# PEER layer: 14 of 128 chunks of hidden activations computed ahead of the rounds, and another order of the splits

## The diff under test

Fourteen chunks (the fourth of each odd round from round 5 on, AHEAD) leave the rounds. Their U products are made behind the queries, in plain fp32 (16 matmuls of 320 columns in place of 48 fp32r ones), GELU is applied there, and the result is stored to HBM and loaded again in its round, where VectorE gates it. The prompt's normalisation comes after the retrieval of the first dense tile, and GpSimd no longer waits for it. Gains, staged scores and the pick table lie elsewhere. In the rounds ScalarE and VectorE split V earlier and U later; VectorE has a second order (DVE_AHEAD) for rounds with a chunk computed ahead, and the gathered rows are spread 7 to 6 over even and odd rounds.

```diff
...
 U_SLOTS = 3
+AHEAD = [ROUND * q + ROUND - 1 for q in range(1, NR, 2)][-14:]
+COMPUTED = [c for c in range(NK) if c not in AHEAD]
+AHEAD_SLOTS, GAINS_AHEAD = 3, len(AHEAD) - 3
 NH = 2
...
-DVE_ORDER = ("p 1 1 1 1 1 1 g0 1 l0 1 1 1 u3 g1 v0 l1 1 1 v1 g2 v2 l2 v3 u4 1 1 g3 1 l3 1 u5 1 1 u6 1 1 "
+DVE_ORDER = ("p 1 1 1 1 1 g0 1 l0 v0 1 v1 1 1 g1 v2 l1 u3 v3 1 1 g2 1 u4 l2 1 1 1 g3 1 l3 1 u5 1 1 u6 1 1 1 "
              "n 1 1 m a0 1 1 1 a1 *")
+DVE_AHEAD = ("p 1 1 1 1 1 g0 1 l0 v0 1 v1 1 g1 v2 l1 v3 1 g2 1 l2 g3 u3 l3 u4 1 1 1 u5 1 1 1 "
+             "n 1 1 m a0 1 1 1 a1 *")
...
         gates_g = gb[:, 2 * D - NG_S * NSLOT:2 * D].rearrange("p (t s) -> p t s", t=NG_S)
-        staged = [big[:, a * D:(a + 2) * D] for a in (2, 4)]
-        gains_p = (big[:, 8 * D:9 * D], big[:, 9 * D:10 * D])
-        gains_s = (big[:, 18 * D:19 * D], big[:, 19 * D:20 * D])
+        staged = [wbuf[:, a * D:(a + 2) * D] for a in (0, 2)]
+        u_ahead = [wbuf[:, (4 + k) * D:(5 + k) * D].rearrange("p (c i) -> p c i", c=DC) for k in range(AHEAD_SLOTS)]
+        x_ahead = xtb[1][:, :, (NG - NT_P) * P:]
+        hid_ahead = [gb[:, D:D + TD], wbuf[:, 7 * D:7 * D + TD]]
+        assert D + TD <= 2 * D - NG_S * NSLOT
+        gains_p = (big[:, 0:D], big[:, D:2 * D])
+        gains_s = (wbuf[:, 0:D], wbuf[:, D:2 * D])
+        assert (len(COMPUTED) - 3) % U_SLOTS == 0
...
         v_in = [sem(f"v_in{e}") for e in range(ROUND)]
+        ua_in = [sem(f"ua_in{k}") for k in range(AHEAD_SLOTS)]
+        ahead_mm, ahead_ev, ahead_in = sem("ahead_mm"), sem("ahead_ev"), sem("ahead_in")
+        ahead_out = [sem(f"ahead_out{k}") for k in range(2)]
         held_out, held_in = sem("held_out"), sem("held_in")
...
+        def nth(c):
+
+            return sum(1 for k in COMPUTED if k < c)
+
         def place_of(t):
...
             total = NSLOT + sum(pieces[r] for r in mine)
-            share = [2 if r < NR - 1 else 1 for r in mine]
+            share = [(7, 6)[r % 2] if r < NR - 1 else 3 for r in mine]
             ends = [total * sum(share[:r + 1 - mine[0]]) // sum(share) - sum(pieces[mine[0]:r + 1]) for r in mine]
...
             sp.wait_ge(wq_mm, 8 * len(QUERY_BLOCKS))
-            for rows, v in zip(gains_p, (ln2_g, ln2_b)):
-                sp.dma_start(rows, v.partition_broadcast(P)).then_inc(gain_in[2], 16)
+
+            def load_ahead(k):
+                if k >= AHEAD_SLOTS:
+                    sp.wait_ge(ahead_mm, k - AHEAD_SLOTS + 1)
+                sp.dma_start(u_ahead[k % AHEAD_SLOTS].rearrange("p c i -> p (c i)"), ut[AHEAD[k]])\
+                    .then_inc(ua_in[k % AHEAD_SLOTS], 16)
+
+            for k in range(AHEAD_SLOTS):
+                load_ahead(k)
             for k, t in enumerate(HELD):
                 sp.wait_ge(sc_ev, 4 * place_of(t) + 4)
                 sp.dma_start(held[k], staged[k]).then_inc(held_out, 16)
+            for k in range(len(AHEAD)):
+                if k == GAINS_AHEAD:
+                    sp.wait_ge(merged_p, NG_P)
+                    for rows, v in zip(gains_p, (ln2_g, ln2_b)):
+                        sp.dma_start(rows, v.partition_broadcast(P)).then_inc(gain_in[2], 16)
+                if k + AHEAD_SLOTS < len(AHEAD):
+                    load_ahead(k + AHEAD_SLOTS)
+                sp.wait_ge(ahead_ev, k + 1)
+                sp.dma_start(hidden[k], hid_ahead[k % 2]).then_inc(ahead_out[k % 2], 16)
             for t in range(NT_P):
...
-            def load_u(c):
-                if c >= U_SLOTS:
-                    sp.wait_ge(h_mm, c - U_SLOTS + 1)
-                sp.dma_start(u_raw[c % U_SLOTS][:, :], ut[c]).then_inc(u_in[c % U_SLOTS], 16)
+            def load_u(n):
+                if n >= U_SLOTS:
+                    sp.wait_ge(h_mm, n - U_SLOTS + 1)
+                sp.dma_start(u_raw[n % U_SLOTS][:, :], ut[COMPUTED[n]]).then_inc(u_in[n % U_SLOTS], 16)
+
+            def load_hidden(c):
+                sp.wait_ge(al_done, c - 1)
+                sp.dma_start(hid[c % 2], hidden[AHEAD.index(c)]).then_inc(ahead_in, 16)
...
             sp.wait_ge(g_out[0], 16 * (ND + 1))
+            for k in range(2):
+                sp.wait_ge(ahead_out[k], 8 * len(AHEAD))
             load_u(0)
             sp.wait_ge(sc_ev, 4 * NT)
             load_u(1)
             store_gates(ND - 1, 1)
+            sp.wait_ge(started, 1)
+            load_u(2)
             sp.wait_ge(held_out, 16 * NH)
             load_held(0)
-            for e in range(ROUND):
+            for e in range(2):
                 load_v(0, e)
-            sp.wait_ge(started, 1)
-            load_u(2)
             sp.wait_ge(g_out[1], 16 * (ND + 1))
             for c in range(2):
                 load_gates(c)
+            for e in range(2, ROUND):
+                load_v(0, e)
             for q in range(NR):
                 for e in range(ROUND):
                     if q:
                         load_v(q, e)
                 for k in range(ROUND):
-                    if q * ROUND + k + 3 < NK:
-                        load_u(q * ROUND + k + 3)
-                    if q * ROUND + k + 2 < NK:
-                        load_gates(q * ROUND + k + 2)
+                    c = q * ROUND + k
+                    if c in COMPUTED and nth(c) + U_SLOTS < len(COMPUTED):
+                        load_u(nth(c) + U_SLOTS)
+                    if c + 2 < NK:
+                        load_gates(c + 2)
+                    if c + 2 in AHEAD:
+                        load_hidden(c + 2)
                 for n in range(1, NH):
                     if q == HELD_AT[n] - 1:
                         load_held(n)
-            sp.wait_ge(h_mm, NK - 2)
+            sp.wait_ge(h_mm, len(COMPUTED) - 2)
             for rows, v in zip(gains_s, (ln2_g, ln2_b)):
...
             pool.wait_ge(iota_done, 5)
-            pool.wait_ge(y_done, NT_P)
             pool.wait_ge(wq_mm, 8 * len(QUERY_BLOCKS))
...
                 hold_scores(t)
+            load_scores(LOOKED[0], NT_P)
+            for k in range(len(AHEAD)):
+                act_e.wait_ge(ahead_mm, k + 1)
+                if k >= 2:
+                    act_e.wait_ge(ahead_out[k % 2], 16 * (k // 2))
+                evac(hid_ahead[k % 2].rearrange("p (h t) -> p h t", h=2), act_psum[k % 2][:, :, 0:HN],
+                     ACT.Gelu_apprx_tanh).then_inc(ahead_ev, 1)
+            gate_exps(NT_P)
+            load_scores(LOOKED[1], NT_P + 1)
             take_std(4, 0, NT_P)
-            load_scores(LOOKED[0], NT_P)
-            load_scores(LOOKED[1], NT_P + 1)
-            gate_exps(NT_P)
+            for k in range(2):
+                act_e.wait_ge(ahead_out[k], 8 * len(AHEAD))
             act_e.wait_ge(held_out, 16 * NH)
...
-            def u_hi(c):
-                act_e.wait_ge(u_in[c % U_SLOTS], 16 * (c // U_SLOTS + 1))
-                evac(uh_sb[c % U_SLOTS][:, :], u_raw[c % U_SLOTS][:, :]).then_inc(uh_done, 1)
+            def u_hi(n):
+                act_e.wait_ge(u_in[n % U_SLOTS], 16 * (n // U_SLOTS + 1))
+                evac(uh_sb[n % U_SLOTS][:, :], u_raw[n % U_SLOTS][:, :]).then_inc(uh_done, 1)
...
                     c = q * ROUND + e
-                    act_e.wait_ge(h_mm, c + 1)
+                    if c in AHEAD:
+                        return
+                    act_e.wait_ge(h_mm, nth(c) + 1)
                     if c >= 2:
...
                 def next_u(k):
-                    if q * ROUND + k < NK:
-                        u_hi(q * ROUND + k)
+                    c = q * ROUND + k - U_SLOTS
+                    if c in COMPUTED and nth(c) + U_SLOTS < len(COMPUTED):
+                        u_hi(nth(c) + U_SLOTS)
                 gelu(0)
                 if q == 0:
                     act_e.wait_ge(g_out[1], 16 * (ND + 1))
                     load_x(0)
                 gated_hi(0)
-                next_u(3)
                 v_hi(q, 0)
+                v_hi(q, 1)
                 gelu(1)
-                v_hi(q, 1)
                 gated_hi(1)
                 v_hi(q, 2)
+                if q * ROUND + ROUND - 1 in COMPUTED:
+                    next_u(3)
+                v_hi(q, 3)
                 gelu(2)
-                v_hi(q, 3)
                 gated_hi(2)
+                if q * ROUND + ROUND - 1 in AHEAD:
+                    next_u(3)
                 next_u(4)
...
             pe.wait_ge(sk_in, 32)
-            for t in (*HELD, *LOOKED[:2]):
+            for t in (*HELD, LOOKED[0]):
                 scores_of(t)
+            for k in range(len(AHEAD)):
+                pe.wait_ge(ua_in[k % AHEAD_SLOTS], 16 * (k // AHEAD_SLOTS + 1))
+                if k >= 2:
+                    pe.wait_ge(ahead_ev, k - 1)
+                for c in range(DC):
+                    for h in range(2):
+                        last = nc.tensor.matmul(act_psum[k % 2][:, h, 0:HN], u_ahead[k % AHEAD_SLOTS][:, c, :],
+                                                x_ahead[:, c, h * HN:(h + 1) * HN], start=(c == 0), stop=(c == DC - 1))
+                last.then_inc(ahead_mm, 1)
```

(52 more changed lines are left out.)

## The program it belongs to

```python
# 256 prompt tokens and 1024 sample tokens, D = 1024; after attention and Fourier mixing:
def peer(x):                                # 128 x 128 experts, 8 heads, top 16 of each
    q = x @ wq; sc = q . subkeys            # scores of both halves of the key
    best, eidx = top16(...)                 # by head, over the pairs of the two top-16 lists
    g = softmax(best)
    act = gelu(x . u[eidx])                 # u, v: 16384 x 1024, fp32
    return sum((g * act) * v[eidx])
x = layer_norm(x + f(x)); x = layer_norm(ALPHA * x + peer(x))
```

## Baseline

| | |
|---|---|
| median of 3 runs | 3461.61 us (3456.54 to 3471.16) |
| profiled execution, its own time | 3448.15 us |
| its span in the profile | 3446.3 us |
| TensorE busy | 3022.8 us (88%) |
| VectorE busy | 2937.1 us (85%) |
| ScalarE / GpSimd busy | 967.9 us (28%) / 1961.0 us (57%) |
| mean granted TensorE clock | 0.945 of full speed |
| L1341, the dense U products | 2048 matmuls of each of three forms |
| L1354, the dense V products | 1280 matmuls of each of three forms |

### One profiled run, no edit

The page is one execution under the profiler, slowest core; times in us unless marked ns, Lnnn a source line. Parts: engine busy times, 40 slices in busy tenths (PEclk is TensorE's granted clock), DMA queues, the critical chain, the costliest instruction groups (busy, mean ns, idle before and its releaser), DMA issues.

```text
span 3446.3 us, 44354 instructions
## 1 busy us (share of the span) xinstructions
PE 3022.8 (88%) x15308; PEld 2427.8 (70%) x15342; DVE 2937.1 (85%) x5509; ACT 967.9 (28%) x1641; POOL 1961.0 (57%) x1660
## 2 busy tenths in 40 slices
PE   8899997777987047786999999999999999999996
PEld 5464443554476036665899989888989999998985
DVE  5359879997998987785989899988888898979898
ACT  1310012553011037784222222222213122222221
POOL 0005777433656668885454554556566666767671
PEclk9799999998998569998999999999999999999998
DMA  8108999655999806467888988788989999999994
GB/s 269 38 26 287 394 401 361 207 169 216 327 332 395 353 13 145 107 140 203 287 301 281 343 286 320 274 333 318 356 316 364 337 347 345 340 347 337 368 341 176
DMA packets 449477, 956.48 MB, mean 278 GB/s; under 512 B 193649, under 2 KB 220401, under 8 KB 448753
## 3 DMA queue, kind: packets, MB, share of 16 engines
q0 software_dynamic: 184320, 671.17, 53.5%
q1 hardware_dynamic: 264944, 282.56, 24.6%
HBM read 902.24 MB, written 51.38 MB: 277 GB/s over the span
## 4 chain that ended last, share of the span: by engine, by line
PE 47%; DVE 3%; issue 2%; DMA 1%; POOL 1%; SPq 1%; ACT 0%; DVEq 0%; POOLq 0%; ACTq 0%
PE twin L1341 24%; PE twin L1354 23%; POOL big L693 1%; SPq L560 1%; DMA u_raw<-in_ut 0%; DMA late_sb<-in_pv,idx_sb 0%; DVE xln L1803 0%; DVE peer_sb L1803 0%; DMA peer_sb<-in_pv,idx_sb 0%; DMA xln<-in_pu,idx_sb 0%; DVE ul_sb L1586 0%; DVE small L1914 0%; PE twin L1310 0%; DVE xln L1927 0%; DVE xln L1929 0%
## 5 line engine op out<-in xcount | busy, mean ns | idle before, releaser
L1341 PE MATMUL twin<-xh_sb,uh_sb 128*128 128x320 f32 x2048 | 471.0, 311 | 39.4 <-issue 16.1
L1341 PE MATMUL twin<-xl_sb,uh_sb 128*128 128x320 f32 x2048 | 469.6, 311 | 0.0
L1341 PE MATMUL twin<-xh_sb,ul_sb 128*128 128x320 f32 x2048 | 469.4, 311 | 0.0
L719 POOL DMA_INDIRECT late_sb<-in_pu,idx_sb x210 | 303.1, 1443 | 166.4 <-DVE big L1792 108.1
L1354 PE MATMUL twin<-vh_sb,ah_sb 128*128 128x512 f32 x1280 | 394.4, 389 | 0.0
L1354 PE MATMUL twin<-vl_sb,ah_sb 128*128 128x512 f32 x1280 | 394.2, 389 | 0.0
L1354 PE MATMUL twin<-vh_sb,al_sb 128*128 128x512 f32 x1280 | 394.2, 389 | 0.0
L719 POOL DMA_INDIRECT late_sb<-in_pv,idx_sb x212 | 295.3, 1393 | 164.8 <-issue 59.1
L1341 PEld LDWEIGHTS twin<-xh_sb,uh_sb 128*128 128x128 f32 x2048 | 346.4, 189 | 44.6 <-issue 42.1
L1341 PEld LDWEIGHTS twin<-xl_sb,uh_sb 128*128 128x128 f32 x2048 | 345.5, 189 | 0.0
L1341 PEld LDWEIGHTS twin<-xh_sb,ul_sb 128*128 128x128 f32 x2048 | 345.1, 189 | 0.0
(11 more groups left out here) (269 smaller groups left out, 6257.6 us busy)
## 6 DMA issues: line engine op xcount, KB each, us to landing
u_raw<-in_ut SPq DMA_DIRECT2D x128, 512.0 KB, 7.1
v_raw<-in_pv SPq DMA_DIRECT2D x128, 512.0 KB, 7.6
spread_gates<-wbuf SPq DMA_DIRECT2D x5, 4096.0 KB, 20.7
spread_gates<-big SPq DMA_DIRECT2D x5, 4096.0 KB, 20.9
gate_sb<-spread_gates SPq DMA_DIRECT2D x64, 320.0 KB, 6.3
big<-spread_gates SPq DMA_DIRECT2D x64, 320.0 KB, 5.5
wbuf<-in_dft_sample SPq DMA_DIRECT2D x4, 2048.0 KB, 20.2
xln<-in_x SPq DMA_DIRECT2D x10, 512.0 KB, 8.0
```

Of the source, the lines that this page charges most:

```text
L719: pool.indirect_dma_start(ring[k], None, (pu, pv)[v], bass.IndirectOffsetOnAxis(ap=idx[:, NG_P + g, c:c + 1], axis=0))\
L1341: last = nc.tensor.matmul(act_psum[e % 2][:, h, 0:HN], lhs[k_u][:, k, :], rhs[:, k, h * HN:(h + 1) * HN], start=(k == 0 and rhs is xh and ...
```

## Forecast, written ahead of the run

The prediction took TensorE to bound the rounds: 3462 us, less 99 for the removed chunks, plus 35 lost in shortened rounds, plus 10 for the stage ahead, gave 3408 us, range 3360 to 3452.

## On the chip

Run time stayed within half a per cent, up by 0.47%.

The changed kernel takes 3480.65 us (median of 7 runs, 3472.25 to 3484.27), the kernel before 3464.73 us in the same session: a ratio of 1.0047, interval 1.0033 to 1.0061. It is 16 us slower, where 54 us faster was forecast. The profiled execution has a span of 3478.8 us.

The account below looks back on a forecast made before the run.

Parts of the forecast that it names:

- TensorE bounds the rounds and gets 99 us back: Rounds: TensorE is the bounding engine, and taking out 14 U chunks of 7.1 us each frees 99 us on it.
- 2 to 3 us lost in each of 14 shortened rounds, 35 us in all: Shortened rounds: chunk 2's GELU, gate, split chain is no longer covered by matmuls, costing about 35 us.
- VectorE at 93% of a pair, in pieces of 1.2 us, and the DMA engines close to 1: Pairs of rounds cut to 105 us: VectorE at 93%, DMA from 0.93 close to 1, so some gain is lost.
- 10 us for the stage ahead: Stage ahead: 7.3 MB of U and 4.6 MB of stores meet gathers filling the queues, adding 10 us.
- A plain fp32 chunk costs 8.5 us: TensorE's hole: a 320-column product takes 0.53 us, a chunk 8.5 us, 14 chunks 120 us.
- The way to the other side: Shortened rounds' queues or VectorE waits return the whole chunk, tables 30 us later: about 3490 us; chance of slower 0.05.

## Afterwards

### Why the prediction was wrong

**Main cause.** The 99 us of matmuls did leave the rounds, but TensorE stopped instead and, behind its stops, ran at the lower clock. In the profiled executions a shortened round took 49.8 us against 55.7 before, and the full round behind it 62.4 against 56.5: a pair of rounds takes 112.2 us in both kernels. VectorE works through a fixed list of gates, splits and gathered rows; when it waits for a row, everything behind is late. Before, TensorE had enough work ahead to hide that: in the rounds from 1940 to 3370 us VectorE waited 68 us for rows and other transfers and TensorE stopped for 13 us. After, VectorE waited 70 us for transfers, and TensorE stopped for 83 us. In rounds 5 to 30 the clock was at half speed for 85 us, against 7 before. That is, by an estimate from the lengths of these rounds, 33 us on top of the stops.

Two reserves had covered the waits, and the change took both: the fourth chunk's matmuls in the shortened rounds, and the early split of the fourth chunk's U in the full ones. With that split put back early, the kernel took 3481.4 us: the stops only moved from the full rounds to the shortened ones. With V's loads left out alone it took 3422.5 us, and with both 3386.8 us, 94 less than the changed one; most full rounds then took 55.4 us and most shortened ones 49.5. The kernel before without V's loads took 3434.0 us. So the change with that split early gains 47 us without V's loads, where few waits for rows are left, and loses 17 us with them.

**TensorE bounds the rounds and gets 99 us back.** The first half was right, and so was the pace: a U chunk costs 7 us (147 ns a matmul; the means in the rows give 146). That a shortened round loses something to the chain of the third chunk was right too, but in most of them it was 1 us (49.5 us, where 55.4 less 7.0 is 48.4) and not 2 to 3. What failed is the step from one shortened round to the sum. Being bound by TensorE was a state with little reserve: VectorE at 348 and 350 us of 400, DMA at 0.93 and 0.94.

**2 to 3 us lost in each of 14 shortened rounds, 35 us in all.** This is the step that failed: the term was missized, and put in the wrong place. The loss was the whole 7 us of the chunk in each pair: 1 us in the shortened round, and nearly 6 us in the full round behind it, which the sum had left at 56 us. The sum had no term for the new order of the splits. In the kernel before, the new order alone cost 35 us (3498.6 us): in nearly every round the low part of the fourth chunk's U then comes out 1 us after TensorE wants it, right behind a wait of 1.75 us for ScalarE. In the changed kernel rounds 1 to 4, ahead of any shortened one, are already 6 us longer. A full round behind a shortened one has that 1 us, the waits for rows ahead of it (3.6 us in the one looked at, whose stop was 3.8 us), and a stretch at half clock (1.6 us).

**VectorE at 93% of a pair, in pieces of 1.2 us, and the DMA engines close to 1.** The two were named and then priced too low. Neither is a limit alone. Leaving out V's loads gave 58 us (30 us in the kernel before), with VectorE's work untouched; halving the products of u rows gave 51 us, with all transfers untouched and the queues at 358 GB/s where they had run at 340. A slot of the ring is asked for again only when VectorE is through with it, so its time and the transfer's time are in one loop. An average share of 0.93 on both says nothing of how long VectorE waits at the start of a round, where 2 MB of V are asked for at once beside the gathers.

**10 us for the stage ahead.** It cost 23 us, from the queries' end to the first store of spread gates. The matmuls were free, as forecast: 14 chunks took 121 us in the hole. The traffic was not. The gathers already moved 411 GB/s and VectorE took a row each 1.3 us; with 11.9 MB more the queues still moved 411, and VectorE was busy for 56 us of 80 where it had been for 75. With 9.7 MB of the new traffic left out, 24 us at that rate, the stage was 23 us shorter, as long as before the change, and the kernel took 3462.2 us, 18 less. The rows of before held this: with the DMA share at 1.03 and VectorE busy for 20 us of 20, a new byte goes on the path. The Trainium skill, in "Perfetto Trace Analysis", section "Engine Utilization", under "Roofline", puts the 16 DMA engines of a core that is active alone at about 435 GB/s in sum. The 411 GB/s of this stage lie just below that.

**A plain fp32 chunk costs 8.5 us.** Right: one was made every 8.6 us, 270 ns for each of two records of 320 columns. (Its 213 ns for a record of 256 columns is 218 by the row it names, 83.4 us for 383.) The Trainium skill, in "FP8 and Floating Point Precision", section "TensorE Precision Notes", gives true fp32 four passes through the array; 540 ns against 147 for an fp32r matmul of that width, 3.7 times as much, agree roughly.

**The way to the other side** in the prediction (queues or VectorE's waits give back the whole chunk, and the ahead stage delays the tables by 30 us) is what happened, in kind: nothing was left of a pair, and the tables came 23 us later. It came out at 3481 and not 3490 us, mainly since that delay was 23 and not 30 us. It was given too little chance.

**What stays open.** How much of V's 58 us is the volume and how much the burst at the start of a round was not tried; nor whether a longer ring of gathered rows would do, nor what the new order costs without VectorE's 1.75 us wait for ScalarE. The sizes by round come from one profiled execution of each kernel, and that of before was 16 us faster than its median; 7 of these are in the trunk and 9 are not placed.

### What to carry to other kernels

When work is taken from the bounding engine, ask what it was hiding. An engine that is busy for 87% of the time, with a fixed list that includes waits for transfers, does not have 13% to spare: list its tasks up to the one that the bounding engine needs next, add the waits seen there, and compare with the time that is left after the cut. Where two engines have fixed lists, check both orders against each other. And measure a reordering alone before it is combined with a cut. Moved work that is free on the engine may not be free on the queues: where their share is 1 and their consumer is always busy, price each moved byte at the rate of that stage.

### What the runs showed of the hardware

- A stop of 3.8 us cost TensorE another 1.6 us: its clock, at the 2.4 GHz level before, was at 1.2 GHz for some 3.6 us after it began again (0.53 us from pair to pair, then 0.29). The stops of 1 us in the kernel before with the new order cost no more than themselves: rounds of 56.4 us against 55.4, and a granted clock of 1.00 from 2400 to 3300 us.
- The DMA queues moved 411 GB/s in 80 us filled with plain fp32 matmuls and 411 in 80 us without any; only the transfers competed.
- With VectorE's products of gathered u rows cut to half, the same transfers ran at 358 GB/s and a share of 0.95, against 340 and 0.92: the share of 0.92 was no ceiling.
